# Rounded keys and queries, output-weight splits, estimates and sums at other places of an attention stage

## The edit

Keys and queries of the next pair are rounded a step or two sooner. VectorE makes seven of the eight low parts of the first half of the output weights, spread over the last steps; GpSimd makes one. ScalarE's high parts stand at other places of the last two steps. Some estimates, a turn and the sums of a long unit change places, and GpSimd's adds of step S0 come ahead of its decays.

```diff
-            return KT <= n < KT * (IN_GROUPS + 1) and n % KT in (2, 3, 4, 5)
+            return KT <= n < KT * (IN_GROUPS + 1) and n % KT in ((2, 3, 4, 5) if n < KT * IN_GROUPS else range(KT - 1))
...
-        ESTIMATES = {(S0, 0): (1, 5), (S0, 1): (1, 6), (S0, 2): (1, 7), (L0, 3): (2, 0), (L1, 0): (2, 1), (L1, 1): (2, 2),
-                     (L1, 2): (2, 3), (L2, 0): (3, 0), (L2, 1): (3, 1), (L2, 2): (3, 2), (L2, 3): (3, 3), (L3, 1): (3, 4)}
+        ESTIMATES = {(S0, 0): (1, 5), (S0, 1): (1, 6), (S0, 2): (1, 7), (L0, 1): (2, 0), (L0, 3): (2, 1), (L1, 1): (2, 2),
+                     (L1, 2): (2, 3), (L2, 0): (3, 0), (L2, 1): (3, 1), (L2, 2): (3, 2), (L2, 3): (3, 3), (L3, 2): (3, 4)}
-        FIRST_ESTIMATES = {NB * IN_GROUPS - 3: {3: 0, 5: 1, 7: 2}, NB * IN_GROUPS - 2: {1: 3, 4: 4, 6: 5},
+        FIRST_ESTIMATES = {NB * IN_GROUPS - 3: {3: 0, 6: 1, 7: 2}, NB * IN_GROUPS - 2: {1: 3, 4: 4, 6: 5},
...
-            if (d % 6, place) == (S0, 4) and d >= 6:
+            if (d % 6, place) == (S1, 1) and d >= 6:
                 return 2 * (d // 6) + 1
...
-            if (d % 6, place) == (S1, 0) and d >= 6:
+            if (d % 6, place) == (S1, 2) and d >= 6:
                 return 2 * (d // 6) - 1
...
-            return 0 if u < 2 else u - 1 - u % 2
+            return 0 if u < 2 else u - 2 + (u % 2 == 0 and e > first_of(u))
...
+                if t == S0 and p >= 1:
+                    add(2 * d - 2)
+                    add(2 * d - 1)
                 for place in range(4):
...
-                if d >= 1:
+                if t != S0:
                     add(2 * d - 2)
                     add(2 * d - 1)
...
-                if d == STEPS - 2:
-                    out_low_parts(range(3))
             add(2 * STEPS - 2)
             add(2 * STEPS - 1)
-            out_low_parts(range(3, KT))
+            low_part(IN_GROUPS, KT - 1)
...
                     exp(2 * d)
+                if gla_at(d, 0) and t != L2:
+                    gla(*gla_at(d, 0))
+                if t == L0 and p + 1 < MH // 2:
+                    round_keys(p + 1, 1)
+                exp(2 * d + 1)
+                if d == STEPS - 1:
+                    out_high_part(5)
+                if gla_at(d, 1):
+                    gla(*gla_at(d, 1))
+                if d == STEPS - 2:
+                    out_high_part(3)
                 if t == S1 and p >= 1:
                     invert(2 * p - 1)
-                if gla_at(d, 0) and t != L2:
-                    gla(*gla_at(d, 0))
-                exp(2 * d + 1)
-                if gla_at(d, 1):
-                    gla(*gla_at(d, 1))
...
                     if t == S0:
                         round_queries(2 * p + 2)
-                    if t == S1:
-                        if p == 0:
-                            act.wait_ge(z_ready, NB * IN_GROUPS)
-                            row_of_ones(1)
+                    if t == S1 and p == 0:
+                        act.wait_ge(z_ready, NB * IN_GROUPS)
+                        row_of_ones(1)
+                    if t == (S0 if p else S1):
                         round_keys(p + 1, 0)
-                    if t == L1:
-                        round_keys(p + 1, 1)
-                        round_queries(2 * p + 3)
                 if t == L0 and p >= 1:
                     mla_mix_hi(2 * p - 1)
+                if t == L0 and p + 1 < MH // 2:
+                    round_queries(2 * p + 3)
...
-                    for k in ((0, 1, 2), (3, 4, 5), (6,))[d - STEPS + 3]:
+                    for k in ((0, 1, 2), (4,), (6,))[d - STEPS + 3]:
                         out_high_part(k)
...
+            OUT_LOWS_AT = {(STEPS - 3, 4): 0, (STEPS - 2, 0): 1, (STEPS - 2, 1): 2, (STEPS - 2, 2): 3, (STEPS - 1, 0): 4,
+                           (STEPS - 1, 1): 5, (STEPS - 1, 2): 6}
...
+                    if (d, place) in OUT_LOWS_AT:
+                        out_low_part(OUT_LOWS_AT[d, place])
-                if d == STEPS - 2:
-                    out_low_parts((2, 3))
-                if d == STEPS - 1:
-                    out_low_parts((4, 5))
...
-                    sums(u, min(first_of(u + 2 + u % 2), len(TILES)))
+                    sums(u, min(first_of(u + 3) if u % 2 else first_of(u + 2) + 1, len(TILES)))
```

More of the change, by code:

```diff
@@ L1022, in add @@
                 pool.tensor_tensor(total, total, p_tile(j)[:, :, seen], ALU.add).then_inc(sum_done, 1)
[L1024 to L1027, removed]
             decays(0)
@@ L1868, in last_mix_lo, with out_low_part @@
                                   ALU.subtract).then_inc(m_mix_lo, 1)
[L1870 to L1877, removed]
+            def out_low_part(k):
+                dve.wait_ge(whi_done, KT * IN_GROUPS + k + 1)
+                tile = row_tile(IN_GROUPS, k)
+                dve.tensor_tensor(w_lo[0][:, tile, :], raw_tile(IN_GROUPS, k), w_hi[0][:, tile, :].bitcast(F32),
+                                  ALU.subtract).then_inc(wlo_done2, 1)
+            OUT_LOWS_AT = {(STEPS - 3, 4): 0, (STEPS - 2, 0): 1, (STEPS - 2, 1): 2, (STEPS - 2, 2): 3, (STEPS - 1, 0): 4,
+                           (STEPS - 1, 1): 5, (STEPS - 1, 2): 6}
             dve.wait_ge(z_stored[1], 16 * NB)
```

## The computation

```python
def reference(x, ...):                       # x: (1, 1024, 1024) float32
    z = rmsnorm(x, attn_norm) @ w_in         # queries, keys, values, gates of both head groups
    o_gla = gated_linear_attention(...)      # 4 heads, chunks of 64
    q, k = rope(rmsnorm(q)), rope(rmsnorm(k))        # 8 heads of 96
    s = einsum('bhqd,bhkd->bhqk', q, k) * 96 ** -0.5
    p = softmax(where(key_chunk <= query_chunk, s, -1e30))
    o_mla = einsum('bhqk,bhkv->bhqv', p, v)
    x = x + concat([o_gla, o_mla]) @ w_out
    h = rmsnorm(x, mlp_norm)
    return x + square(relu(h @ w_up)) @ w_down
```

## Where the time went without the edit

| | |
|---|---|
| median of 3 runs | 1156.24 us (1154.32 to 1156.28) |
| the profiled execution | 1153.7 us, span 1152.0 us |
| TensorE matmuls busy | 1116.6 us, 97% of the span |
| VectorE, ScalarE, GpSimd busy | 751.8, 478.0, 533.9 us |
| 225 to 440 us (attention and its edges) | TensorE busy 194.6 of 215.0 us, VectorE 115.31, ScalarE 115.44, GpSimd 104.17 |
| granted TensorE clock in that stretch | 0.97 of full speed |

### One profiled run, no edit

How to read it: one execution, slowest core, us unless ns; L and a number is a source line. 1 busy time by engine, 2 the same in 40 slices (tenths; PEclk the granted TensorE clock), 3 DMA queues, 4 the chain that set the end, 5 groups by cost and what they waited for, 6 DMA issues and landing times.

```text
span 1152.0 us, 14085 instructions
## 1 busy us (share of the span) xinstructions
PE 1116.6 (97%) x5094; PEld 878.5 (76%) x5094; DVE 751.8 (65%) x982; ACT 478.0 (41%) x869; POOL 533.9 (46%) x389
## 2 busy tenths in 40 slices
PE   7999999998989998999999999999999999999998
PEld 7978887864554556887788888888887888888887
DVE  5565867564555532167587855785796888888863
ACT  5353544435646554056423223332434444344341
POOL 2332513105364576036844444445545665565562
PEclk8999999999989999999999999999999999999999
DMA  7232523450221206123433344231689784356632
GB/s 244 71 128 73 173 86 107 124 139 31 74 54 39 73 17 259 37 92 128 124 132 128 115 151 137 92 119 73 210 290 350 244 289 150 129 183 225 200 121 85
DMA packets 101716, 158.37 MB, mean 137 GB/s; under 512 B 9360, under 2 KB 43232, under 8 KB 101648
## 3 DMA queue, kind: packets, MB, share of 16 engines
q1 hardware_dynamic: 100032, 152.83, 40.6%
q10 hardware_dynamic: 1296, 4.46, 1.2%
q0 software_dynamic: 320, 0.19, 0.2%
HBM read 115.47 MB, written 41.94 MB: 137 GB/s over the span
## 4 chain that ended last, share of the span: by engine, by line
PE 84%; DVE 7%; POOL 3%; issue 2%; ACT 2%; DMA 2%; SPq 0%; DVEq 0%; ACTq 0%; POOLq 0%
PE ps L2152 81%; DVE m_nm L1848 1%; PE ps L2248 1%; DMA raw<-in_w_in_dram 1%; DVE t_all L1924 1%; POOL tx_lo L1063 1%; DVE dr_lo L1924 1%; DMA up_raw<-in_w_up_dram 1%; POOL p_first L1022 1%; PE ps L2167 1%; POOL ua_lo L1068 0%; DVE stage L1924 0%; POOL a_lo L1063 0%; DVE xn L1562 0%; PE ps L2319 0%
## 5 line engine op out<-in xcount | busy, mean ns | idle before, releaser
L2152 PE MATMUL ps<-dr_hi,dl_hi 128*128 128x512 f32 x448 | 174.6, 390 | 1.6 <-DVE dr_lo L1924 1.6
L2152 PE MATMUL ps<-dr_hi,dl_lo 128*128 128x512 f32 x448 | 174.3, 389 | 0.0
L2152 PE MATMUL ps<-dr_lo,dl_hi 128*128 128x512 f32 x448 | 174.3, 389 | 0.0
L1068 POOL TENSOR_TENSOR ua_lo<-up_raw,ua_hi 128x1024 fp32r<-128x1024 f32 x46 | 116.6, 2539 | 117.5 <-ACT ua_hi L1106 117.5
L1092 POOL TENSOR_TENSOR dl_lo<-l_raw,dl_hi 128x512 fp32r<-128x512 f32 x64 | 103.3, 1637 | 68.3 <-ACT dl_hi L1106 67.9
L1092 POOL TENSOR_TENSOR dl_lo<-s_all,dl_hi 128x512 fp32r<-128x512 f32 x48 | 74.7, 1576 | 58.8 <-ACT dl_hi L1106 58.0
L2152 PE MATMUL ps<-a_hi,ua_hi 128*128 128x512 f32 x256 | 99.9, 390 | 0.9 <-POOL ua_lo L1068 0.9
L2152 PE MATMUL ps<-a_lo,ua_hi 128*128 128x512 f32 x256 | 99.6, 389 | 0.0
L2152 PEld LDWEIGHTS ps<-dr_hi,dl_hi 128*128 128x128 f32 x448 | 84.1, 188 | 20.4 <-issue 2.8
L2152 PE MATMUL ps<-a_hi,ua_lo 128*128 128x512 f32 x256 | 99.6, 389 | 0.0
L2152 PEld LDWEIGHTS ps<-dr_hi,dl_lo 128*128 128x128 f32 x448 | 84.1, 188 | 17.4
(11 more groups left out here) (259 smaller groups left out, 2446.8 us busy)
## 6 DMA issues: line engine op xcount, KB each, us to landing
r_raw<-in_w_down_dram SPq DMA_DIRECT2D x144, 256.0 KB, 3.5
hidden<-stage SPq DMA_DIRECT2D x72, 256.0 KB, 2.1
up_raw<-in_w_up_dram SPq DMA_DIRECT2D x16, 1024.0 KB, 5.6
l_raw<-hidden SPq DMA_DIRECT2D x64, 256.0 KB, 3.5
raw<-in_w_in_dram SPq DMA_DIRECT2D x24, 256.0 KB, 3.2
z_gla<-z_stage SPq DMA_DIRECT2D x16, 256.0 KB, 2.0
raw<-in_w_out_dram SPq DMA_DIRECT2D x16, 256.0 KB, 3.5
xs<-in_x_dram SPq DMA_DIRECT2D x8, 512.0 KB, 8.6
```

Of the source, the lines that this page charges most:

```text
L1068: pool.tensor_tensor(ua_lo[n % UP_RING][:, :, :], up_source(g, product), ua_hi[n % UP_RING][:, :, :].bitcast(F32), ALU.subtract).then_inc( ...
L2152: return pe.matmul(dst, lhsT, rhs, start=start, stop=stop, skip_group_check=onto)
```

## On the chip

The changed kernel takes 1135.20 us (median of 4 runs, 1134.42 to 1136.01); the kernel before took 1155.28 us (1153.46 to 1156.28) in the same comparison.

What follows compares the result with a forecast made beforehand. The prediction took TensorE, busy 97% of the span, to bound the kernel. Its terms, 6.6 + 4.0 - 1.5 = 9.1 us, gave a forecast of 1147.0 us, range 1142.5 to 1151.5 us.

Steps and rivals of the forecast that it cites:

- The wait for rounded queries: First estimate of the third long step, three times: rounding queries and keys two steps sooner saves 2.2 us each, 6.6 us.
- The wait for the output weights: Near the attention stage's end: VectorE splitting seven of eight weights, ScalarE copying after the exponentials, saves 4.0 of 4.56 us.
- idle time, 20.4 us in the stage: Attention stage: TensorE busy 194.6 of 215.0 us, so at most 20.4 us of idle can be won.
- The charge of 1.5 us for the new order: First long step: key rounding ahead of an exponential and an inversion costs 0.5 us each, 1.5 us in all.
- The way to the other side: Moved roundings and splits delay inversions, masks and maxima, some 3.5 us in each of four pairs: about 1160 us; slower 0.04.

## Afterwards

### Why the prediction was wrong: the direction and the waits were right, the price of a wait was not

**The main cause.** The kernel is 20.1 us faster (1155.28 to 1135.20 us) because two kinds of long wait of TensorE are gone, and with them the low clock behind them, which the prediction left out. In the traces the attention stage, from the first estimate to the first product with a low part of the output weights, fell from 207.50 to 188.70 us: 12.5 us are idle time of TensorE (20.24 to 7.75 us), 6.3 us are the same matmuls run faster (187.26 to 180.95 us). With the releases left where they were and TensorE only given spare transposes while it waited, the kernel before took 1145.60 us, against 1155.22 us without them; 6.3 us of this are the clock, which no longer fell (5.9 us in the stage, 0.4 us of faster matmuls right behind it), and the rest does not come from these stretches.

**The wait for rounded queries: right.** The prediction took 2.2 us from each of three waits of 2.65 us, 6.6 us in all, because the copy of the turned maxima ends the wait next. The waits became 0.42 us each, 2.23 us less, 6.7 us in all. With the rounding alone put back, the three waits came back and the kernel took 1147.74 us, 12.5 us over the changed kernel: of the 10.2 us that the stage grew, 7.1 us were idle time and 3.1 us slower matmuls.

**The wait for the output weights: right, a little small.** The prediction counted 4.0 of 4.56 us. The whole wait went; in its place came one of 1.5 us for GpSimd's last sum, right behind the stage, which the prediction did not have. With the splits and copies of the weights alone put back, the wait was 4.62 us again and the kernel took 1141.94 us, 6.7 us more; the stage grew by 5.5 us, of which 1.0 us is slower matmuls (181.90 against 180.95 us).

**The step that failed: a wait was priced by its length alone.** The prediction set idle time, 20.4 us in the stage, as the most that could be won, and took the work behind a wait to move up as it is; its sum, 6.6 + 4.0 - 1.5, holds no term for that work. In the kernel before, after the second and third of the three waits of 2.65 us and after the one of 4.56 us, TensorE worked on at a mean granted clock of 0.53, 0.68 and 0.67 in the next 5 to 7 us. The four score products behind the second wait took 3.62 us, and 1.88 us with the spare work in the wait. From the end of the second wait to the end of the third, TensorE took 49.82 us; from the first to the second, where the clock had not fallen, it took 46.76 us for the same 198 matmuls: 3.06 us for one fall, more than the wait itself. The sign of it was there: the granted clock of 225 to 440 us, 0.97 in the kernel before, is under 1.00, and it was not followed up in shorter stretches.

The Trainium skill, TensorE: Matmul & The Clock Gate, section "What's actually happening", says that the throttled clock is the default state, which activity lifts, with two levels of 1.2 and 2.4 GHz; the trace agrees, with 1.00 ahead of the second wait, 0.50 from 327 to 331 us behind it, and 1.00 again from 333 us, TensorE being busy from the end of the wait on. The section "Terms" of the same page of the Trainium skill puts the penalty at the throttled time times the share of the clock that is held back. By that, 49.82 us at a mean granted clock of 0.93 gives an estimate of 3.5 us; measured against the neighbouring stretch it is 3.06 us.

**The charge of 1.5 us for the new order: wrong in sign.** The key rounding ahead of an inversion was to cost 0.5 us in each of three pairs. The waits for inversions, 0.7 us before, are gone in the changed kernel. With estimates, turn, sums and adds put back and the early rounding kept, they were 0.7 us again, no longer than before; the stage grew by 1.4 us. So no cost of the rounding there is seen, and the new places gain about 1.4 us. The way to the other side that the prediction named, moved roundings and splits that delay maxima and inversions, did not come either: TensorE's waits for both, in the stage, fell from 6.8 to 3.6 us.

**What is left over.** Some 1.3 us of the 19.7 us between the two profiled spans lie before the first estimate (229.8 against 228.5 us), where the change moves next to nothing. The low clock of the first 20 us lasts for different times there: the granted clock from 8 to 20 us was 0.72 in the trace before, 0.86 in the one after and 1.00 in the one with spare work. The kernels with one part put back start their first estimate at 228.3 to 230.8 us, with 1.00 in those 12 us where it is 228.3 and 0.72 where it is 230.0 and 230.8, so nothing shows this part to be the change's. What follows the stage took 714.7 us before and 715.1 us after.

**The forecast against the measured sum.** Between the two traces the forecast of 9.1 us is 10.6 us short of the 19.7 us: 6.3 us are the clock in the stage, 3.4 us idle time in it (12.5 against 9.1 us, 1.5 of them the charge that did not come), 0.9 us lie outside. The stage grew by 10.2, 5.5 and 1.4 us with the rounding, the weights and the order put back, each alone: 17.1 of the 18.8 us between the two traces. The idle time adds up: 7.1, 4.6 and 1.0 us, together 12.6 against 12.5. What is missing is slower matmuls, as the falls of the clock cost more in the trace before (3.06 us behind the second wait) than with the rounding put back (47.75 less 46.14, 1.61 us).

### What to carry to other kernels

Price a wait of TensorE twice: its own length, and the matmuls behind it at the clock that the rows show there; look at the granted clock in short stretches behind each of the longest waits (here 2.65 and 4.56 us) before summing. A mean of 0.97 over 215 us hid three stretches of 5 to 7 us at 0.53 to 0.68, worth about a third of the whole gain (6.3 of 19.7 us). Where such a wait can't be removed, spare matmuls inside it are worth a trial: here the clock that they kept up was worth 6.3 us, 0.5% of the kernel.

### What the runs showed that was not expected

- A wait of 2.65 us was enough for the clock to fall, but not each time: behind the first of three like waits it stayed at 1.00, in the kernel before as with the rounding put back; behind the second and third it fell in both. What tells the first apart was not tried. Behind the third wait of the kernel before TensorE had been at work for 1.4 us at 0.99 (375.63 to 377 us) before it went on at 0.50 (377 to 380 us).
- What a fall costs differs at the same place, behind the second wait: 3.06 us lost in the kernel before, 1.61 us in the changed kernel with the rounding put back.
- Twenty transposes of a 128x128 identity, 2.35 us of spare work that nothing reads, kept the clock at 1.00 behind each of the three waits, and cost no time there, since the estimate behind them still waited 0.47 us for ScalarE.
